# A two-layer hybrid trunk on one core: the FFN's last groups by token tile, and the recurrence's gating in two halves

## The chip, the cores and the metric

One core of a Trainium2 chip runs the whole forward pass in a single launch. The metric is the device time in microseconds. Three runs of the kernel before took 1617.69, 1618.31 and 1624.5 us; the median is 1618.31 us. Five engines work from queues of their own, each strictly in order, and meet only at semaphores: TensorE (PE, matmuls and transposes), VectorE (DVE), ScalarE (ACT), GpSimd (POOL) and SyncE (SP, which issues the weight DMAs).

## The reference, cut to what matters

256 tokens of width 1024 pass through two layers. Layer 0 is an attention and a dense SwiGLU of width 2816 (the FFN below); layer 1 is a gated linear recurrence with 8 heads and a mixture of 8 experts of which each token takes 2. Every sub-layer is wrapped in a modulation whose vectors come from a conditioning input, and in a LayerNorm:

```python
mods = einsum('bd,ldm->lbm', silu(c), ada_w) + ada_b[:, None, :]
for i in range(DEPTH):
    shift_m, scale_m, gate_m, shift_f, scale_f, gate_f = split(mods[i], 6)
    u = x * (1 + scale_m) + shift_m
    y = moba_mixer(u, ...) if i % 2 == 0 else hgrn2_mixer(u, ...)
    x = layer_norm(ALPHA * x + (1 + gate_m) * y, ...)
    u = x * (1 + scale_f) + shift_f
    y = (silu(u @ w_gate) * (u @ w_up)) @ w_down if i % 2 == 0 else moe_swiglu(u, ...)
    x = layer_norm(ALPHA * x + (1 + gate_f) * y, ...)
```

In the recurrence, after the heads: `o = o * rsqrt(mean(o**2, per head) + eps) * norm_w * silu(g)`, then `o @ w_out`.

## The kernel before, in words

All matrices are f32. Each weight is read from HBM in parts of 128 partitions x 2048 elements (1 MB). A part is split in two: ScalarE writes the high half w_hi (L608), VectorE the rest w_lo (L1565), and TensorE multiplies three times (L994 to L996): high by high, high by low, low by high. The left sides are split in the same way (l_hi, l_lo; hf_hi, hf_lo in the FFN). So a product of 128 tokens by 512 columns over a depth of 1024 is 24 matmuls, over half the depth 12.

The list RAW (plan_stream, L67) is the order in which SyncE issues the parts; six raw buffers are free again when VectorE has read them, in the order of RAW. The four buffers of split parts are free when TensorE has used them (`used`, L402). VectorE and ScalarE make the parts where the code says `splits.ahead(unit, more)`: all up to so many parts behind that unit.

The unit "ada" j is a block of 512 columns of the modulation weights. It is not split: VectorE multiplies it by the conditioning vector, four operations for each of its two parts (ada_part, L1568, operations at L1579 and L1585), and when one of these parts stands ahead of a weight part in RAW, before_experts (L1598) does it ahead of that part's low half. TensorE adds up the partitions (add_partitions, L1057), and VectorE reads the sums (ada_read).

The tokens are two tiles of 128, t = 0 and 1. The FFN runs in groups g = 0 to 5 of 512 columns, the last of 256. In each, gate(g, t) and up(g, t) are products, ScalarE takes silu, VectorE multiplies (make_h, L1820), TensorE turns the result (turn_h), ScalarE and VectorE split it (L745, L1830), and down(g, t) adds to the four output banks Y_B, two of each tile. TensorE does gate(g, 0), down(g-1, 1), gate(g, 1), up(g, 0), turn, up(g, 1), down(g, 0), turn; two ada units lie in each group from 1 to 4.

A LayerNorm of tile t is, on VectorE: gated (bank times gate row, L1653), residual (L1666), variance (L1673 on), a square root on ScalarE, and normalized (L1684), which writes x_t. The gate row is a modulation vector on all partitions: TensorE multiplies ones by a diagonal matrix (gate_row_product, L1077, L1081), ScalarE copies it out (take_gate_row, L654). Then TensorE turns x_t in two groups of four blocks (turn_x, L1068, L1054), ScalarE applies the modulation and makes l_hi (split_left, L633 and L639), and VectorE makes l_lo (L1619). GpSimd meanwhile finishes x in place, with the LayerNorm's weights, in four operations (whole_x, L569 and L571), released when the turns are in.

The recurrence has 16 products, items 0 to 15 (REC_ITEMS): columns u of tile t. After items 1 to 8 TensorE turns the item before (turn_stage), and VectorE copies it from the bank (L1883). Then, in the loop over the heads (L1265 on TensorE, L1920 on VectorE), TensorE makes scores and states, VectorE masks the scores and scans the states, and TensorE adds up the output in Y_B. After the loop ScalarE copies and squares the output, VectorE takes the mean of the squares and multiplies by its root and by silu(g) (L1942 to L1954), TensorE turns it, and it is split as the left side of the output product, "rwo" 0 and 1.

## Time and profile before

| | |
|---|---|
| median of 3 runs | 1618.31 us (1617.69 to 1624.5) |
| the profiled execution | 1621.49 us, of which the span of its instructions is 1619.5 us |
| TensorE busy | 1506.1 us, 93% |
| VectorE busy | 1324.9 us, 82% |
| ScalarE busy | 993.2 us, 61% |
| GpSimd busy | 42.6 us, 3% |
| mean granted TensorE clock | 0.971 |

The profile is of one execution. TensorE's busy time counts a matmul from its start to its modelled end, and matmuls overlap. "Idle before" names what ended a wait. Times within the span are counted from its start.

### The profile page before, as it was taken

The page shows a single profiled execution, that of the slowest core. Times are in us where ns is not written, and L with a number is a line of the kernel's source. Part 1 is how long each engine was busy: PE and PEld are TensorE (multiplying, and loading weights), DVE is VectorE, ACT ScalarE, POOL GpSimd, SP SyncE. Part 2 cuts the span into 40 slices and gives each one's busy share as a digit, 9 for nine tenths or more (in the row PEclk, how much of TensorE's full clock was granted, in tenths as well). Part 3 has the DMA queues.
Part 4 walks back from the last instruction along what each step waited for, and adds up shares of the span by engine and source line. Part 5 has one row for each costly group of instructions (what it writes and reads, how often), then busy time and mean ns, then how long its engine had stood idle before and what let it go on. Part 6 is the DMA issues. An engine that isn't in the chain of part 4 may idle for free.

```text
span 1619.5 us, 17540 instructions
## 1 busy us (share of the span) xinstructions
PE 1506.1 (93%) x7059; PEld 1243.1 (77%) x7060; DVE 1324.9 (82%) x1198; ACT 993.2 (61%) x894; POOL 42.6 (3%) x46
## 2 busy tenths in 40 slices
PE   2897999998898789999999999999999999999995
PEld 2675778887677677888888888888888888888874
DVE  6885788776568689888888888888888988988996
ACT  2544543344447337777777777777777777777772
POOL 0000200001100003000000000000000000000000
PEclk9999999999898789999999999999999999999997
DMA  9891678876357148999999999999999999999990
GB/s 345 309 317 71 208 241 321 306 237 220 109 176 264 30 176 289 388 359 359 383 348 355 366 347 362 359 345 365 360 352 355 364 357 346 358 366 351 367 360 31
DMA packets 163195, 482.65 MB, mean 298 GB/s; under 512 B 8876, under 2 KB 11020, under 8 KB 163108
## 3 DMA queue, kind: packets, MB, share of 16 engines
q1 hardware_dynamic: 160644, 477.23, 80.6%
q10 hardware_dynamic: 2464, 4.23, 0.8%
q8 instruction: 58, 0.95, 0.2%
q14 instruction: 29, 0.24, 0.0%
HBM read 480.38 MB, written 1.05 MB: 297 GB/s over the span
## 4 chain that ended last, share of the span: by engine, by line
PE 54%; DVE 6%; issue 1%; ACT 1%; DVEq 0%; ACTq 0%
PE bank L994 17%; PE bank L996 17%; PE bank L995 17%; DVE w_lo L1565 4%; PE bank L1054 1%; ACT w_hi L600 1%; PE bank L1352 1%; PE bank L1358 0%; DVE tok L2107 0%; PE bank L1359 0%; DVE hf_lo L1830 0%; DVE stat L1673 0%; DVE y_t L1666 0%; DVE y_t L1653 0%; DVE arena L2045 0%
## 5 line engine op out<-in xcount | busy, mean ns | idle before, releaser
L1565 DVE TENSOR_TENSOR w_lo<-raw,w_hi 128x2048 fp32r<-128x2048 f32 (+1 forms) x407 | 922.9, 2295 | 111.3 <-ACT w_hi L600 86.8
L600 ACT ACTIVATE w_hi<-raw 128x2048 fp32r<-128x2048 f32 x336 | 639.8, 1918 | 173.6 <-PE bank L996 173.3
L994 PE MATMUL bank<-w_hi,l_hi 128*128 128x512 f32 (+1 forms) x1376 | 547.7, 398 | 25.4 <-DVE w_lo L1565 8.2
L996 PE MATMUL bank<-w_hi,l_lo 128*128 128x512 f32 (+1 forms) x1376 | 538.1, 391 | 0.0
L995 PE MATMUL bank<-w_lo,l_hi 128*128 128x512 f32 (+1 forms) x1376 | 537.2, 390 | 0.0
L994 PEld LDWEIGHTS bank<-w_hi,l_hi 128*128 128x128 f32 x1376 | 261.9, 190 | 81.3 <-issue 15.7
L996 PEld LDWEIGHTS bank<-w_hi,l_lo 128*128 128x128 f32 x1376 | 261.2, 190 | 55.5
L995 PEld LDWEIGHTS bank<-w_lo,l_hi 128*128 128x128 f32 x1376 | 262.1, 190 | 51.3 <-issue 0.2
L994 PE MATMUL bank<-w_hi,hf_hi 128*128 128x512 f32 x536 | 212.5, 396 | 3.7 <-DVE hf_lo L1830 3.3
L996 PE MATMUL bank<-w_hi,hf_lo 128*128 128x512 f32 x536 | 210.3, 392 | 0.0
L995 PE MATMUL bank<-w_lo,hf_hi 128*128 128x512 f32 x536 | 210.0, 392 | 0.0
L608 ACT ACTIVATE w_hi<-raw 128x2048 fp32r<-128x2048 f32 (+1 forms) x71 | 131.0, 1863 | 85.0 <-PE bank L996 54.5
L1585 DVE SCALAR_TENSOR_TENSOR acc<-raw,ccol,acc 128x512 f32<-128x512 f32 x168 | 126.2, 751 | 5.8
L994 PEld LDWEIGHTS bank<-w_hi,hf_hi 128*128 128x128 f32 x536 | 101.5, 189 | 27.2 <-DVE hf_lo L1830 6.5
L996 PEld LDWEIGHTS bank<-w_hi,hf_lo 128*128 128x128 f32 x536 | 101.4, 189 | 21.8
L995 PEld LDWEIGHTS bank<-w_lo,hf_hi 128*128 128x128 f32 x536 | 101.6, 189 | 20.8
L745 ACT ACTIVATE hf_hi<-bank 128x512 fp32r<-128x512 f32 (+1 forms) x68 | 40.3, 592 | 113.9 <-PE bank L1054 59.8
L1830 DVE TENSOR_TENSOR hf_lo<-bank,hf_hi 128x512 fp32r<-128x512 f32 (+1 forms) x68 | 46.0, 677 | 19.1 <-ACT hf_hi L745 19.1
L652 ACT ACTIVATE tok<-bank 128x512 f32<-128x512 f32 x36 | 20.9, 596 | 65.2 <-PE bank L996 56.6
L1054 PE MATMUL bank<-ident,tok 128*128 128x128 f32 x304 | 46.9, 281 | 11.7 <-DVE tok L1954 7.9
L1054 PEld LDWEIGHTS bank<-ident,tok 128*128 128x128 f32 x304 | 38.3, 144 | 21.6 <-DVE tok L1954 8.5
L875 ACT ACTIVATE big_a<-bank,modf 128x128 f32<-128x128 f32 x64 | 24.1, 458 | 28.0 <-PE bank L1352 23.0
(244 smaller groups left out, 789.0 us busy)
## 6 DMA issues: line engine op xcount, KB each, us to landing
raw<-in_moe_w_gate SPq DMA_DIRECT2D x112, 1024.0 KB, 7.2
raw<-in_moe_w_up SPq DMA_DIRECT2D x112, 1024.0 KB, 7.3
raw<-in_moe_w_down SPq DMA_DIRECT2D x112, 1024.0 KB, 7.3
raw<-in_ada_w SPq DMA_DIRECT2D x48, 1024.0 KB, 6.4
raw<-in_rec_w_in SPq DMA_DIRECT2D x16, 1024.0 KB, 5.8
raw<-in_attn_w_in SPq DMA_DIRECT2D x12, 1024.0 KB, 7.0
raw<-in_ffn_w_down SPq DMA_DIRECT2D x11, 1024.0 KB, 4.9
raw<-in_ffn_w_gate SPq DMA_DIRECT2D x10, 1024.0 KB, 5.2
```

What stands on the lines that cost most here:

```text
L600: act.activation(w_hi[:, m % SPLITS, :], raw[:, raw_i % SLOTS, :], ACT.Copy).then_inc(hi_ready, 1)
L608: act.activation(w_hi[:, m % SPLITS, 0:n], raw[:, i % SLOTS, 0:n], ACT.Copy).then_inc(hi_ready, 1)
L652: act.activation(dst, b[:, 0:dst.free_size()], func, **kw).then_inc(pair_free, 1)
L745: act.activation(hf_hi[:, 0:width // P, :].rearrange("p k s -> p (k s)"), TURN_B[:, 0:width], ACT.Copy).then_inc(ready, 1)
L875: ins = act.activation(temp_flat[:, k * P:(k + 1) * P], bank[:, j * P:(j + 1) * P], ACT.Identity, scale=modf[:, 2, 0, k:k + 1], bias=modf[ ...
L994: pe.matmul(dst, hi, w_hi_k, start=start, stop=False)
L995: pe.matmul(dst, hi, w_lo_k, start=False, stop=False)
L996: return pe.matmul(dst, lo, w_hi_k, start=False, stop=stop)
L1054: ins = pe.transpose(dst[:, j * P:(j + 1) * P], ins_of(j), ident[:])
L1565: dve.tensor_tensor(w_lo[:, m % SPLITS, 0:n], raw[:, raw_i % SLOTS, 0:n], w_hi[:, m % SPLITS, 0:n].bitcast(F32), ALU.subtract).then_inc(ra ...
L1585: ins = dve.scalar_tensor_tensor(out=dst, in0=w[:, k, :], scalar=ccol[:, kk:kk + 1], in1=dst, op0=ALU.mult, op1=ALU.add)
L1830: dve.tensor_tensor(hf_lo[:, 0:width // P, :].rearrange("p k s -> p (k s)"), TURN_B[:, 0:width], hf_hi[:, 0:width // P, :].rearrange("p k ...
```

## The change

1. FFN. Groups 0 to 3 are as before. Groups 4 and 5 are run in one sequence in which tile 0 is complete earlier. The gate and up weights of group 5 (256 columns) come as one part each. The gate row of this LayerNorm is made in group 3. A second pair of buffers (hf2) holds the left side of down(4, 1).
2. The turns of x_t ahead of the FFN and of the recurrence write the banks Y_B in place of the two banks of the products (turn_z); whole_x is released by gate(0, 1) in the FFN, and by recurrence item 3.
3. ada 19 and ada 20 move from the FFN's end and the recurrence's end to stand between the parts of rec 2 and rec 3.
4. Gating after the heads: heads 0 to 3 are squared and gated inside the loop over the heads (mean_square, gate_heads), heads 4 to 7 behind it. The output product runs the first half of its depth, heads 0 to 3, for all four banks, then the second half.

```diff
-ADA_IN_FFN = [[10], [11, 12], [13, 14], [15, 16], [17, 18], [19]]
-ADA_LATE = 20
+ADA_IN_FFN = [[10], [11, 12], [13, 14], [15, 16], [17, 18], []]
+ADA_LATE = 21
...
+    return 1 if unit[0] in ("gate", "up", "down") and unit[1] == len(FGROUPS) - 1 else 2
...
+for h in range(2):
+    for i in range(2):
+        RAW.insert(RAW.index((("rec", 2 + i), h)), (("ada", ADA_LATE - 2 + i), h))
+i = RAW.index((("rwo", 0), 1))
+RAW[i], RAW[i + 1] = RAW[i + 1], RAW[i]
...
-            whole_x(0, x_t, early_rows, [(pair_full, PAIR_AT["mod1"] + 2 * (t + 1)) for t in range(NT)])
-            whole_x(1, x_t, early_rows, ((pair_full, PAIR_AT["mod2a"] + 2), (pair_full, PAIR_AT["mod2b"] + 2)))
+            whole_x(0, x_t, early_rows, [(gate_full, NT)] * NT)
+            whole_x(1, x_t, early_rows, [(pair_full, rec_at(3) + 1)] * NT)
...  (TensorE)
+            def turn_z(stage, t):
+                pe.wait_ge(z_ready, NT * (stage - 1) + t + 1)
+                for half in range(2):
+                    turn_four(Y_B[2 * t + half], lambda j: x_t[:, t, (4 * half + j) * P:(4 * half + j + 1) * P])\
+                        .then_inc(zturn_full, 1)
...
+                if g == 3:
+                    pe.wait_ge(silu_ready, NT * g + 1)
+                    gate_row_product(1)
+                    pe.wait_ge(pair_free, PAIR_AT["gate_row1"] + 1)
                 gate(g, 1)
...
+            g = last_g - 1
+            gate(g, 0)
+            down(g - 1, 1)
+            add_partitions(ADA_IN_FFN[g][0])
+            gate(g, 1)
+            up(g, 0)
+            add_partitions(ADA_IN_FFN[g][1])
+            turn_h(g, 0)
+            up(g, 1)
             gate(last_g, 0)
-            down(last_g - 1, 1)
-            add_partitions(ADA_IN_FFN[last_g][0])
+            down(g, 0)
+            gate(last_g, 1)
+            pe.wait_ge(h_ready, NT * g + 2)
             up(last_g, 0)
-            gate(last_g, 1)
             turn_h(last_g, 0)
-            pe.wait_ge(silu_ready, steps)
-            gate_row_product(1)
+            up(last_g, 1)
+            turn_h(g, 1)
             down(last_g, 0)
-            pe.wait_ge(pair_free, PAIR_AT["gate_row1"] + 2)
-            up(last_g, 1)
             turn_h(last_g, 1)
-            turn_x(2, [0])
+            down(g, 1, (hf2_hi, hf2_lo))
             down(last_g, 1)
+            turn_z(2, 0)
...
             for i, (u, t) in enumerate(REC_ITEMS):
-                product(claim(), ("rec", u), t).then_inc(pair_full, 1)
-                if i == 0:
-                    turn_x(2, [1])
+                b = claim()
+                half_product(b, ("rec", u), t, 0)
+                if i == 1:
+                    turn_z(2, 1)
+                half_product(b, ("rec", u), t, 1).then_inc(pair_full, 1)
                 if 1 <= i <= 4 * NT:
                     turn_stage(i - 1)
+                if i in (4, 7):
+                    add_partitions(ADA_LATE - (2 if i == 4 else 1))
...  (in the loop over the heads, ahead of the last head's output)
+                if i == NH:
+                    turn_o(0, 0)
...
+            turn_o(1, 0)
+            for u in range(2):
+                pe.wait_ge(sq_ready, 2 * (u + 1))
+                pe.wait_ge(o_ready, 2 * (u + 1))
+                for t in range(NT):
+                    half_product(Y_B[2 * t + u], ("rwo", u), t, 0)
+            for t in range(NT):
+                turn_o(t, 1)
             gate_row_product(2)
+            for t in range(NT):
+                for u in range(2):
+                    half_product(Y_B[2 * t + u], ("rwo", u), t, 1).then_inc(y_full, 1)
+                if t == 0:
+                    add_partitions(ADA_LATE + 2)
+            turn_z(3, 0)
...  (VectorE, the FFN's end)
+            splits.ahead(("up", g), 1)
+            make_h(g, 0)
+            turned_low(NT * g + 1, W, hf_hi_ready, hf_ready)
             splits.ahead(("up", last_g), 0)
+            make_h(g, 1)
+            splits.ahead(("up", last_g), 1)
+            splits.ahead(("up", last_g), 2)
             make_h(last_g, 0)
+            turned_low(NT * g + 2, width, hf_hi_ready, hf_ready)
+            splits.ahead(("down", last_g), 0)
+            make_h(last_g, 1)
+            turned_low(NT * g + 3, W, hf_hi_ready, hf_ready, (hf2_hi, hf2_lo))
+            splits.ahead(("down", last_g), 1)
+            turned_low(NT * g + 4, width, hf_hi_ready, hf_ready)
             gated(1, 0)
             residual(1, 0)
             variance(0)
             normalized(1, 0)
             splits.ahead(("down", last_g), 2)
-            left_lows(8, [0])
+            left_low(0, 0, 9)
             gated(1, 1)
             residual(1, 1)
+            left_low(0, 1, 10)
             variance(1)
+            normalized(1, 1)
             splits.ahead(("rec", 1), 0)
-            normalized(1, 1)
             left_lows(8, [1])
...  (VectorE, the heads)
+            def gate_heads(half, t):
+                hs, cs = slice(4 * half, 4 * half + 4), slice(half * W, (half + 1) * W)
+                dve.wait_ge(rms_ready, 2 * half + t + 1)
+                step(dve.reciprocal(rms[:, t, 0, hs], rms[:, t, 1, hs]))
...
+                step(dve.tensor_tensor(heads, heads, rms[:, t, 0, hs].unsqueeze(2).to_broadcast([P, 4, HD]), ALU.mult))
+                settled()
+                dve.tensor_tensor(tok[:, t, cs], tok[:, t, cs], y_t[:, t, cs], ALU.mult).then_inc(o_gated, 1)
             for h in range(NH):
+                if h == 6:
+                    gate_heads(0, 0)
+                if h == 7:
+                    gate_heads(0, 1)
...
+                if h == 4:
+                    mean_square(0)
+            splits.ahead(("rwo", 1), 0)
+            left_low(0, 0, 13)
+            left_low(1, 0, 14)
             make_diag(2)
+            mean_square(1)
+            gate_heads(1, 0)
+            gate_heads(1, 1)
+            ada_part(ADA_LATE + 2, 0)
+            left_low(0, 1, 15)
+            left_low(1, 1, 16)
+            ada_part(ADA_LATE + 2, 1)
```

VectorE's loop over the recurrence's items is unchanged: before items 2 and 3 it makes the first and the second part of rec 2, before item 4 both parts of rec 3, each time behind the copy of the item before, and now with the ada part that stands ahead of it. mean_square reduces the squares of four heads of both tiles. ScalarE's queue follows: Square ahead of Copy for each half, the roots inside the loop, and the split of the first half ahead of the second half's squares.

## Rows read from the trace of the kernel before

**Rows 1.** Stretches: us; busy of PE, PEld, DVE, ACT, POOL; clock, DMA share, GB/s.
```profile
384.80:427.80 43.00, 29.73 (x120) 22.93 (x121) 31.77 (x31) 21.41 (x36) 12.29 (x4) 0.80 0.40 136
427.80:475.70 47.90, 47.69 (x225) 38.83 (x223) 23.38 (x24) 22.01 (x18) 0.00 (x0) 1.00 0.39 132
...
544.70:608.80 64.10, 49.31 (x232) 39.85 (x233) 52.06 (x124) 29.43 (x58) 0.00 (x0) 0.81 0.34 116
608.80:1619.00 1010.20, 990.71 (x4560) 819.86 (x4560) 883.06 (x549) 730.87 (x540) 16.17 (x4) 0.99 0.93 344
```
**Rows 2.** Waits of TensorE, 380 to 430 us: total, times, longest.
```profile
PE bank L1054 <- DVE x_t L1684: 9.9, 2, 6.5
```
**Rows 3.** Waits of TensorE, 520 to 612 us.
```profile
PE bank L1054 <- DVE tok L1954: 7.9, 2, 7.2
```
**Rows 4.** Waits of TensorE, 185 to 230 us.
```profile
PE bank L994 <- DVE l_lo L1619: 6.4, 2, 3.6
```
**Rows 5.** Stretches as in rows 1, of single steps on TensorE.
```profile
368.93:372.04 3.11, 3.11 (x28) 3.11 (x27) 2.13 (x4) 0.60 (x1) 0.00 (x0) 1.00 0.90 337
428.02:433.76 5.74, 5.74 (x29) 4.71 (x28) 0.69 (x1) 2.36 (x2) 0.00 (x0) 1.00 0.01 3
343.92:344.88 0.96, 0.96 (x10) 0.95 (x9) 0.96 (x1) 0.70 (x1) 0.00 (x0) 1.00 1.03 410
385.45:387.43 1.98, 1.98 (x4) 0.67 (x4) 1.98 (x2) 1.95 (x4) 0.00 (x0) 1.00 0.47 173
439.87:446.12 6.25, 6.04 (x29) 4.63 (x28) 2.89 (x2) 4.11 (x3) 0.00 (x0) 1.00 0.54 185
556.69:564.20 7.51, 7.51 (x27) 6.08 (x26) 4.63 (x7) 4.93 (x11) 0.00 (x0) 0.75 0.07 4
534.05:536.36 2.31, 2.31 (x26) 1.90 (x25) 1.43 (x5) 0.33 (x1) 0.00 (x0) 1.00 0.00 0
524.89:529.16 4.27, 4.27 (x25) 3.42 (x24) 2.41 (x7) 0.00 (x0) 0.00 (x0) 0.50 0.89 330
```
**Rows 6.** Timeline of VectorE, 385 to 424 us: start, us, line, what, idle before.
```profile
391.00 1.29 DVE L1653 TENSOR_TENSOR y_t<-bank,tok 128x512 f32<-128x512 f32 x2 [3.15 <-PE bank L996]
...
397.33 0.81 DVE L1684 TENSOR_SCALAR x_t<-y_t,stat 128x1024 f32<-128x1024 f32 x1
398.06 4.49 DVE L1565 TENSOR_TENSOR w_lo<-raw,w_hi 128x2048 fp32r<-128x2048 f32 x2
```
**Rows 7.** Timeline of VectorE, 182 to 206 us.
```profile
185.11 1.29 DVE L1653 TENSOR_TENSOR y_t<-bank,tok 128x512 f32<-128x512 f32 x2 [1.80 <-PE bank L996]
...
202.88 2.60 DVE L1619 TENSOR_TENSOR l_lo<-big_a,l_hi 128x512 fp32r<-128x512 f32 x2
...
205.92 0.75 DVE L1585 SCALAR_TENSOR_TENSOR acc<-raw,ccol,acc 128x512 f32<-128x512 f32 x1
```
**Rows 8.** Timeline of ScalarE, 383 to 424 us.
```profile
399.41 1.51 ACT L633 ACTIVATE big_a<-bank,modf 128x128 f32<-128x128 f32 x4 [2.31 <-PE bank L1054]
400.95 0.63 ACT L639 ACTIVATE l_hi<-big_a 128x512 fp32r<-128x512 f32 x1
```
**Rows 9.** Timeline of GpSimd.
```profile
185.62 2.35 POOL L571 TENSOR_TENSOR x_t<-x_t,tok 128x1024 f32<-128x1024 f32 x1
...
202.00 2.34 POOL L571 TENSOR_TENSOR x_t<-x_t,tok 128x1024 f32<-128x1024 f32 x1
...
615.96 4.33 POOL L571 TENSOR_TENSOR tok<-tok,big_a 128x1024 f32<-128x1024 f32 x1
```
**Rows 10.** Timeline of VectorE, 610 to 632 us.
```profile
615.18 18.31 DVE L1565 TENSOR_TENSOR w_lo<-raw,w_hi 128x2048 fp32r<-128x2048 f32 x5 [1.55 <-ACT w_hi L600]
```
**Rows 11.** Timeline of VectorE, 545 to 594 us.
```profile
549.31 1.22 DVE L1952 TENSOR_TENSOR tok<-tok,rms 128x1024 f32<-128x1024 f32 x1
...
587.36 1.28 DVE L1653 TENSOR_TENSOR y_t<-bank,tok 128x512 f32<-128x512 f32 x2
...
592.38 0.81 DVE L1684 TENSOR_SCALAR x_t<-y_t,stat 128x1024 f32<-128x1024 f32 x1
```

More of the change, by code:

```diff
@@ L367, in raw_source @@
                 lo, n = a * W, W
-            return columns(w, lo, n)[:, 4 * h:4 * h + 4, :], 4 * n
+            k = KD // parts_of(unit)
+            return columns(w, lo, n)[:, k * h:k * h + k, :], k * n
         def columns(w, lo, n):
@@ L413, in used @@
                 return y_full, (4 if kind == "rwo" else 0) + NT + a + 1
+            if kind == "down" and a == len(FGROUPS) - 2:
+                return down_done, NT * (a + 2) - 1
             return {"gate": gate_full, "up": up_full, "down": down_done}[kind], NT * (a + 1)
@@ L757, in _ @@
                     load_ln_rows(0, 1)
+                if g == 3:
+                    splits.ahead(("gate", g), 2)
+                    take_gate_row()
                 splits.ahead(("gate", g), 3)
@@ L772, in _ @@
             modulate_folded(1, 0)
+            splits.ahead(("rec", 1), -1)
+            deviation(1, 1)
             splits.ahead(("rec", 1), 0)
-            deviation(1, 1)
             for i, (u, t) in enumerate(REC_ITEMS):
@@ L1012, in wide_part, with whole_part @@
                 return ins
+            def whole_part(dst, unit, t, n):
+                if t == 0:
+                    pe.wait_ge(raw_used, RAW_AT[unit, 0] + 1)
+                whi, wlo = chunks(SPLIT_AT[unit, 0], KD, n)
+                ts = slice(t * P, (t + 1) * P)
+                for k in range(KD):
+                    ins = three_passes(dst[:, 0:n], l_hi[:, k, ts], l_lo[:, k, ts], whi[:, k, :], wlo[:, k, :],
+                                       start=(k == 0), stop=(k == KD - 1))
+                return ins
             def half_product(dst, unit, t, h, n=W):
                 if unit in LEFTS:
-                    pe.wait_ge(l_lo_ready, 4 * LEFTS.index(unit) + 2 * t + h + 1)
+                    pe.wait_ge(l_lo_ready, 4 * LEFTS.index(unit) + (2 * h + t if unit == ("rwo", 0) else 2 * t + h) + 1)
                 if t == 0:
@@ L1027, in product, with down_part @@
             def product(dst, unit, t, n=W):
+                if parts_of(unit) == 1:
+                    return whole_part(dst, unit, t, n)
                 half_product(dst, unit, t, 0, n)
                 return half_product(dst, unit, t, 1, n)
-            def down_part(banks, k0, m, start, stop):
+            def down_part(banks, k0, m, start, stop, left=(hf_hi, hf_lo)):
                 whi, wlo = chunks(m, 2, D)
@@ L1101, in _ @@
                 add_partitions(a)
-            turn_x(0, [1])
+            turn_x([1])
             def project_qkv(u):
@@ L1210, in _ @@
             turn_h(0, 1)
-            last_g = len(FGROUPS) - 1
-            for g in range(1, last_g):
+            for g in range(1, last_g - 1):
                 gate(g, 0)
```

222 lines of the change are left out of this document (113 added, 109 removed).

## The prediction

> **What bounds the kernel now.** I read the stretches of the span first [rows 1]. From 608.8 us to the end TensorE is busy for 990.71 of 1010.20 us: the experts are bound by matmuls, and no line of theirs changes. So the change is decided before 608.8 us, and a microsecond saved there moves everything behind it forward. The reader is to see three kinds of stretch: 384.8 to 427.8 us (end of the FFN, first recurrence products), where TensorE is busy for 29.73 of 43.00 us at a clock of 0.80; 427.8 to 475.7 us (recurrence products), where it is full (47.69 of 47.90); and 544.7 to 608.8 us (gating, output product, router), 49.31 of 64.10 us. Then I read TensorE's waits in the thin stretches. At the FFN's end two waits for x_t, the normalized rows, cost 9.9 us, one of them 6.5 us [rows 2]. Before the output product the wait for the gated heads costs 7.9 us [rows 3]. At the FFN's start two waits for l_lo cost 6.4 us [rows 4].
>
> **Prices.** 24 matmuls of 512 columns take 5.74 us, of 256 columns 3.11 us; one add_partitions 0.96 us; a gate row product 1.98 us [rows 5]. The same 24 wide matmuls took 7.51 us where the granted clock was 0.75, between its levels of 1.2 and 2.4 GHz: a stall that lowers the clock costs some 1.8 us more. A weight part's low half takes VectorE 2.25 us (4.49 for two) [rows 6]. An ada part is four operations of about 0.75 us [rows 7], say 3.0 us.
>
> **1, the FFN's end (gain 13.5 us).** I follow the new order on the time axis of before, from the end of up(4,1) at 363.3 us. TensorE then has gate(5,0) 3.1, down(4,0) 5.6, gate(5,1) 3.1, up(5,0) 3.1, turn 0.4, up(5,1) 3.1, turns 1.0, down(5,0) 2.8, down(4,1) 5.6, down(5,1) 2.8: 30.6 us, less some 0.1 us by which each follows into the tail of the one before, with one new wait of 0.6 us for the product h(5,0), which now stands right behind up(5,0). It ends at 393.7 us. Token tile 0 is complete when down(5,0) ends, at 385.2 us, so 8.5 us of matmuls of tile 1 cover its normalization. VectorE starts on it at 389.3 us only, as the first rec part and the last low half stand ahead of it (2.25 + 0.4, behind a ScalarE table load). The chain from gated to the end of normalized took 391.00 to 398.14 us before [rows 6]; without the two FFN operations that stood inside it (0.8 us, and their waits) it takes 5.6 us, to 394.9. TensorE turns the tile (1.1 us), ScalarE needs 0.6 + 1.5 + 0.6 us to the split [rows 8], VectorE 0.7: the first rec product starts at 398.6 us. Its second half ends at 404.6. The next needs the low halves of rec 1, which stand behind tile 1's whole chain on VectorE and come at 406.9 us. It takes 5.7 us and holds tile 1's turns (1.1): item 2 starts at 413.7. Two stalls of over 2 us may lower the clock for a part of item 0; I add 0.8: 414.5, where before it started at 428.0 [rows 5]. Ends: 14.3 us with no clock lost; 11 us with the clock low for both products. The SyncE queue issues four DMAs fewer up to here (groups of 256 columns come whole, ada 19 goes later); nothing waits for them.
>
> **2, the gate row in group 3 (cost 2.0 us).** It moves into a stretch where TensorE never waits. Its 1.98 us count in full; ScalarE's copy of the first half ends with the second product, so the next gate waits about 0.1 us. Ends: 1.98 and, if ScalarE is held by its split, 3.
>
> **3, ada 19 and 20 among the recurrence products (cost 16.3 us).** Here the change takes back what step 1 gave. The four parts more are no matter for the DMAs, whose share is 0.39 in that stretch [rows 1], but for VectorE. VectorE now has, between its copies for items 1 to 4, an ada part ahead of each of rec 2's and rec 3's four parts, in the order of the DMAs. After the copy of item 2 (426.6 us) it owes ada 19's second part, 3.2 us with its read, and a low half, 2.25, so rec 2's second half is ready at 432.0, while TensorE wants it 2.8 us after item 4's start, at 428.4: a wait of 3.6 us, where before item 4 lost 0.5 (6.25 against 5.74 [rows 5]). Moreover GpSimd's four operations on x_t are released by item 3, so they start at 425.5 us, with this work. Of what an operation of GpSimd does to VectorE there are two kinds of row. Beside L571 (202.00 to 204.34 us) two l_lo, whose inputs both lie in SBUF, took 2.60 us, and beside that of 185.62 us two of gated's, which read a bank, took 1.29 [rows 7, 9]. In 615.18 to 631.29 us five low halves took 18.31 us in place of 11.3, and GpSimd's own operations 4.33 in place of 2.34 [rows 9, 10]: they take turns, and each operation of GpSimd holds VectorE for up to 2.25 us. No row shows SCALAR_TENSOR_TENSOR of ada beside GpSimd. It reads two SBUF tensors, so the nearest row is the low half's, and I take the full price: 4 x 2.25, less 1.2 that the copy from the bank hides: 7.8 us. The other end is nothing for the ada operations and 0.6 us for the low half. So item 4 waits 11.6 us. Over the old item 4 that is 11.1; the clock falls after such a wait, 1.5; two add_partitions 1.9; rec 3's second half, behind two ada parts and two low halves (10.6 us of VectorE against 8.8 of TensorE), another 1.85. Sum 16.3.
>
> The Trainium skill, "SBUF — State Buffer", section "Who interferes with whom", says that a VectorE instruction with two SBUF inputs and a GpSimd instruction that reads SBUF lock each other out for the whole instruction. That covers ada's operation, which no row here shows; by that rule step 3 is 16.3 us, without it 8.9.
>
> **4, the FFN's start (cost 1.5 us).** GpSimd's first four operations move from beside the l_lo to behind gate(0,1). The l_lo then take 0.7 us each: the two waits of 6.4 us [rows 4] shrink by 2.8, and the second no longer lowers the clock (1.8): 4.6 us gained by the end of gate(0,1), 207.7 us. From there GpSimd takes turns with ada 10 and three low halves, 9 us, and VectorE is full: down(0,0) waits 1.85 and 1.1 us, the turn of h(0,1) 2.4, and the clock may fall (1.7). gate(1,0) ends at 231.2 to 232.9, before at 230.55. I take +1.5; with ada unhindered it is -1.9, with no hindrance at all -4.6.
>
> **5, the heads and the output product (gain 6.2 us).** The loop costs TensorE 2.31 us a head at full clock [rows 5] and VectorE some 1.5. The new work in it: two reductions with their wait 1.35 us late, gate_heads of half the size of L1952's 1.22 us, twice 0.65 + 0.2 each [rows 11], so 1.6: the loop ends 2.85 us later, at 547.5. But the output product's first halves start at 549.3 (before 556.7), 48 matmuls, 10.95 us, beside the second half's gating, which ends at 557.2. Then come four-block turns, ScalarE's split with the gate row between (to 564.5), the second halves 11.4 and one add_partitions: y of tile 0 at 570, of tile 1 at 576.4. VectorE has one ada unit less (6 us). Its gated for tile 1 waits for make_diag at 580.4; the chain behind it to x_t took 587.36 to 593.20 [rows 11], 5.84 us: 586.3, a gain of 7.0. If the clock is low for one stretch at the start of the first halves, 5.2. I take 6.2.
>
> **The sum:** 1.5 + 2.0 - 13.5 + 16.3 - 6.2 = +0.1 us on the profiled execution's 1621.49 us (span 1619.5). That execution lies 3.2 us over the median of the runs, 1618.31, so I predict 1618.5 us.
>
> **Rivals.**
> A, the forecast: GpSimd and ada take turns. For it: five low halves in 18.31 us [rows 10]. Its own range, by the ends of steps 1, 4 and 5 and the clock: 1611 to 1626.
> B, ada is not held, only the low halves are: step 3 is 8.9, step 4 is -1.9, the sum -10.7: 1607.6 us. For it: gated kept its 0.65 us each beside GpSimd. Against it: that one reads a bank.
> C, slower: VectorE's gating between heads 5, 6 and 7 breaks TensorE's run into pieces, the clock falls there, and from head 6 on the loop pays 4.27 us a head in place of 2.31 [rows 5], three heads 5.9; the first two first halves then cost 1.8 more each: 9.5 on top of A, 1628 us. It decides from the point where the waits in the loop lower the clock. Against it: they are 0.75 to 0.9 us each by the sum, and item 4's wait of 0.5 us left the clock at 1.00 [rows 5]; for it: the heads' matmuls are small, and the first of them ran at 0.50.
>
> **Chances.** A measurement of this kernel can tell about 0.5%, 8 us, from no change. A has 0.52 (0.08 of it faster than that, 0.37 within, 0.07 slower), B 0.28 (0.23 faster, 0.05 within), C 0.15 (0.11 slower, 0.04 within), what I have not thought of 0.05 (0.02, 0.01, 0.02). So faster 0.33, within 0.47, slower 0.20. The range 1604 to 1627 us holds A, nearly all of B and the lighter half of C.
>
> **What would show it.** Step 1: item 2 of the recurrence starts some 13 us earlier against the end of up(4,1). Step 2: no wait over 0.5 us in group 3. Step 3: one TensorE wait of about 11 us for w_lo in rec 2, ada operations of over 2 us, GpSimd's four in place of 2.3 us from item 3 on; a wait of 4 us and ada operations of 0.75 show B. Step 4: waits for w_lo and h in group 0. Step 5: output product's first matmul 2 us behind the loop, and x_t of tile 1 6 us earlier against the loop's start; a clock of 0.5 in the last heads shows C. The sum is wrong above all if GpSimd's turns do not fall on ada 19, or if the DVE queue has more room there than I read.

## The result, and the profile after

The changed kernel takes 1614.22 us (median of 20 runs, 1608.47 to 1621.15), the kernel before beside it 1621.46 us (20 runs): a ratio of 0.9962, 95% interval 0.9952 to 0.9972, 0.38% faster, some 6 us by the ratio (the two medians lie 7.2 us apart). The forecast was +0.1 us. The time lies inside the range and within 0.5%, but the kernel did get faster. The kernel before now has a median 3.15 us above the 1618.31 us on which the forecast of 1618.5 us stood, so the differences count and not the times. The profiled execution has a span of 1612.0 us in place of 1619.5.

I cut both traces at the same places of TensorE's work: the turn of x_t ahead of the FFN, the ends of gate(1,0) and up(4,1), the starts of recurrence items 2 and 8, of the loop over the heads, and of the experts. First the kernel before (columns as in [rows 1]):

```profile
181.20:230.55 49.35, 42.91 (x190) 34.94 (x190) 38.00 (x39) 23.25 (x32) 10.23 (x4) 0.93 0.64 215
230.55:363.29 132.74, 130.69 (x622) 109.33 (x621) 102.96 (x114) 51.79 (x38) 0.00 (x0) 1.00 0.82 289
363.29:428.02 64.73, 51.29 (x257) 42.09 (x256) 43.22 (x47) 27.32 (x42) 12.29 (x4) 0.87 0.54 187
428.02:464.07 36.05, 35.84 (x171) 29.30 (x170) 17.34 (x12) 15.75 (x14) 0.00 (x0) 1.00 0.38 127
464.07:522.59 58.52, 51.24 (x231) 41.68 (x229) 47.60 (x51) 41.13 (x55) 0.34 (x1) 0.94 0.64 224
522.59:608.76 86.17, 71.12 (x423) 57.59 (x425) 64.36 (x160) 30.92 (x60) 0.00 (x0) 0.82 0.33 114
```

The same stretches of the changed kernel, and its experts, which answer to the last row of [rows 1]:

```profile
181.20:229.43 48.23, 42.24 (x190) 33.67 (x190) 40.84 (x36) 23.27 (x32) 15.88 (x4) 0.96 0.64 206
229.43:363.70 134.27, 132.66 (x626) 110.00 (x626) 103.95 (x116) 53.74 (x40) 0.00 (x0) 1.00 0.84 302
363.70:413.58 49.88, 44.65 (x246) 37.82 (x244) 30.38 (x34) 24.25 (x36) 0.00 (x0) 0.97 0.49 168
413.58:465.37 51.79, 40.01 (x187) 32.52 (x186) 36.91 (x32) 17.72 (x17) 10.51 (x4) 0.90 0.51 178
465.37:522.22 56.85, 49.56 (x230) 40.55 (x230) 47.00 (x52) 40.32 (x55) 0.35 (x1) 0.96 0.63 223
522.22:602.04 79.82, 70.32 (x417) 57.39 (x417) 59.23 (x160) 30.00 (x61) 0.00 (x0) 0.83 0.29 97
602.04:1611.50 1009.46, 990.30 (x4560) 819.35 (x4560) 884.37 (x549) 731.81 (x541) 15.73 (x4) 0.99 0.93 345
```

The differences of the lengths are the steps, one below the other:

| stretch | step | forecast | measured |
|---|---|---|---|
| FFN's start | 4 | +1.5 | -1.1 |
| groups 1 to 4 | 2 | +2.0 | +1.5 |
| FFN's end, items 0 and 1 | 1 | -13.5 | -14.9 |
| items 2 to 7 | 3 | +16.3 | +15.7 |
| items 8 to 15 | none | 0 | -1.7 |
| heads to router | 5 | -6.2 | -6.4 |
| experts and the end | none | 0 | -0.8 |

The third and fourth rows are the reading of this case: two terms of 15 us that cancel. In the fourth, TensorE's busy time grew by only 4 us while the stretch grew by 16. Its waits, 412 to 466 us:

```profile
PE bank L1041 <- DVE w_lo L1651: 11.8, 2, 10.3
```

The longest is item 4's. VectorE has nothing but work in that time; its timeline from 425 us on, and GpSimd's (columns as in [rows 6]):

```profile
425.71 0.69 DVE L1976 COPY big_a<-bank 128x512 f32<-128x512 f32 x1 [0.27 <-PE bank L1114]
426.31 0.15 DVE L1681 TENSOR_TENSOR modc<-bank,bias_c 128x4 f32<-128x4 f32 x1
426.38 10.21 DVE L1671 SCALAR_TENSOR_TENSOR acc<-raw,ccol,acc 128x512 f32<-128x512 f32 x4
436.52 2.28 DVE L1651 TENSOR_TENSOR w_lo<-raw,w_hi 128x2048 fp32r<-128x2048 f32 x1
```

```profile
425.38 2.41 POOL L589 TENSOR_TENSOR x_t<-x_t,tok 128x1024 f32<-128x1024 f32 x1 [201.21 <-PE bank L1043]
427.87 2.67 POOL L591 TENSOR_TENSOR x_t<-x_t,tok 128x1024 f32<-128x1024 f32 x1
430.50 2.80 POOL L589 TENSOR_TENSOR x_t<-x_t,tok 128x1024 f32<-128x1024 f32 x1
433.38 2.67 POOL L591 TENSOR_TENSOR x_t<-x_t,tok 128x1024 f32<-128x1024 f32 x1
```

Four operations of ada 19 beside four of GpSimd: 10.21 us, where four alone take 3.11 (ada 20's, at 449.98 us of the same trace). The waits at the other places: 364 to 414 us, where [rows 2] had 9.9 us for x_t,

```profile
PE bank L1041 <- issue: 2.7, 1, 2.7
PE bank L1041 <- DVE w_lo L1651: 1.2, 2, 0.9
PE bank L1114 <- DVE x_t L1770: 0.8, 1, 0.8
```

(The first of these, for which the view names no releaser, is item 0's wait; VectorE's l_lo for it ended at 398.47 us, 0.1 us before item 0 started.)

185 to 230 us, where [rows 4] had 6.4 us for l_lo,

```profile
PE bank L1041 <- DVE l_lo L1705: 3.6, 2, 2.0
PE bank L1240 <- DVE tok L1910: 2.0, 1, 2.0
PE bank L1041 <- DVE w_lo L1651: 0.4, 1, 0.4
```

and 520 to 603 us, where the 7.9 us of [rows 3] for the gated heads have gone and the longest is

```profile
PE bank L1114 <- DVE x_t L1770: 2.6, 1, 2.6
```

### The profile page after: what moved, and what is told of

It reads as the page before. It is cut to its first block, busy times and chain, and to the rows that moved or that the text cites. A ratio compares the mean times of both kernels' runs of the same rounds, so it can differ in the third digit from the quotient of the medians.

```text
span 1612.0 us, 17551 instructions
## 1 busy us (share of the span) xinstructions
PE 1502.1 (93%) x7060; PEld 1240.2 (77%) x7060; DVE 1331.1 (83%) x1206; ACT 993.3 (62%) x894; POOL 46.1 (3%) x46
## 4 chain that ended last, share of the span: by engine, by line
PE 55%; DVE 7%; issue 1%; ACT 1%; DVEq 0%; ACTq 0%
PE bank L1041 17%; PE bank L1043 17%; PE bank L1042 17%; DVE w_lo L1651 4%; PE bank L1114 1%; ACT w_hi L620 1%; PE bank L1438 1%; PE bank L1444 0%; PE bank L1445 0%; DVE tok L2221 0%; DVE hf_lo L1915 0%; DVE stat L1759 0%; DVE y_t L1752 0%; DVE y_t L1739 0%; DVE arena L2159 0%
## 5 line engine op out<-in xcount | busy, mean ns | idle before, releaser
L1651 DVE TENSOR_TENSOR w_lo<-raw,w_hi 128x2048 fp32r<-128x2048 f32 x405 | 931.1, 2327 | 106.8 <-ACT w_hi L620 86.0
L620 ACT ACTIVATE w_hi<-raw 128x2048 fp32r<-128x2048 f32 x336 | 639.5, 1918 | 164.8 <-PE bank L1043 164.7
L1041 PE MATMUL bank<-w_hi,hf_hi 128*128 128x512 f32 x528 | 208.0, 394 | 3.6 <-DVE hf_lo L1915 3.0
L1043 PE MATMUL bank<-w_hi,hf_lo 128*128 128x512 f32 x528 | 206.0, 390 | 0.0
L1042 PE MATMUL bank<-w_lo,hf_hi 128*128 128x512 f32 x528 | 205.5, 389 | 0.0
L628 ACT ACTIVATE w_hi<-raw 128x2048 fp32r<-128x2048 f32 x69 | 130.8, 1911 | 76.9 <-PE bank L1043 43.6
L1671 DVE SCALAR_TENSOR_TENSOR acc<-raw,ccol,acc 128x512 f32<-128x512 f32 x168 | 133.4, 794 | 5.6
```

Source lines behind the costliest of these rows:

```text
L620: act.activation(w_hi[:, m % SPLITS, :], raw[:, raw_i % SLOTS, :], ACT.Copy).then_inc(hi_ready, 1)
L628: act.activation(w_hi[:, m % SPLITS, 0:n], raw[:, i % SLOTS, 0:n], ACT.Copy).then_inc(hi_ready, 1)
L1041: pe.matmul(dst, hi, w_hi_k, start=start, stop=False)
L1042: pe.matmul(dst, hi, w_lo_k, start=False, stop=False)
L1043: return pe.matmul(dst, lo, w_hi_k, start=False, stop=stop)
L1651: dve.tensor_tensor(w_lo[:, m % SPLITS, 0:n], raw[:, raw_i % SLOTS, 0:n], w_hi[:, m % SPLITS, 0:n].bitcast(F32), ALU.subtract).then_inc(ra ...
```

## The experiments

The kernels are the changed one with the edit shown, or with the further edits that are named, and all ratios are to the kernel before, run on the same chip beside them. They say what each step is made of, since the whole is a sum of terms that cancel.

### Step 3: who holds VectorE at item 4

Late GpSimd:

```diff
-whole_x(1, x_t, early_rows, [(pair_full, rec_at(3) + 1)] * NT)
+whole_x(1, x_t, early_rows, [(pair_full, rec_at(6) + 1)] * NT)
```

> GpSimd's four operations on x_t are released by recurrence item 6 in place of item 3, so that ada 19 and 20 are past when they start. Theory (VectorE's ada operations and GpSimd's take turns): ada 19's four SCALAR_TENSOR_TENSOR, 10.21 us in the changed kernel, fall to 3.1 us; item 4's wait for w_lo falls from 10.27 to some 3.3 us (copy and read 0.85, ada 3.1, a low half 2.28 from 425.7 us, wanted at 428.6) and its second twelve matmuls take 2.85 in place of 4.97 us. GpSimd's four now meet the low halves of rec 4 and take 9 us of turns, which item 8 sees by under 1 us. Gain over the changed kernel 7 to 9 us: ratio to the kernel before 0.991 to 0.992. Rival (the wait is for the sum of VectorE's work and the weights' landing, GpSimd's place does not matter): the wait stays over 8 us, the ratio at 0.996. Second rival (the low halves of rec 4 or ScalarE's evictions of items 8 and 9, which wait for GpSimd's end, become the new wait): item 8 or item 10 waits 4 us or more, ratio 0.993 to 0.995.

Measured: 1605.91 us, ratio 0.9903 (0.9886 to 0.9919). Item 4 waits 3.15 us, and ada 19's four operations are back at their own price:

```profile
423.64 3.10 DVE L1671 SCALAR_TENSOR_TENSOR acc<-raw,ccol,acc 128x512 f32<-128x512 f32 x4
426.66 2.28 DVE L1651 TENSOR_TENSOR w_lo<-raw,w_hi 128x2048 fp32r<-128x2048 f32 x1
...
450.25 8.00 DVE L1651 TENSOR_TENSOR w_lo<-raw,w_hi 128x2048 fp32r<-128x2048 f32 x2
```

GpSimd's operations now fall on two low halves, which take 8.00 us (last line) in place of 4.5, and nobody waits for them: TensorE's waits behind them are those of the changed kernel. So some 7 us of the 10.3 are GpSimd's turns. The first rival is out, the second did not appear.

Parts early:

```diff
-splits.ahead(("rec", 1), max(0, i - 1))   # VectorE, items 0 to 3
+splits.ahead(("rec", 1), i)
```

> VectorE makes ada 19 and 20 and the low halves of rec 2 and rec 3 one recurrence item earlier (ahead of the copy of the item before), GpSimd's release stays at item 3. Theory: ada 19's parts run at 416 to 425 us, mostly before GpSimd starts at 425.4, at 0.78 us each; item 4 waits under 1 us for w_lo; GpSimd now takes turns with ada 20 and the low halves of rec 3, and item 6 waits for these, some 2.3 and 2.6 us. Against 10.27 + 1.51 us of waits and 2.1 us of low clock in the changed kernel the gain is 8 to 9 us: ratio 0.990 to 0.992. Rival (the weights' landing or their high halves by ScalarE set the wait): VectorE idles for hi_ready or a transfer, item 4 still waits 5 us or more, ratio 0.994 to 0.997. Rival (the delayed copies of the turned rows hold TensorE's turns): new waits of turn_stage on VectorE's copies of 1 us and more per item.

Measured: 1605.01 us, ratio 0.9898 (0.9882 to 0.9915). Item 4 does not wait. Item 6 waits 1.8 us, and a turn waits 2.8 us for VectorE's copy, which now stands behind ada 20: the second rival's wait, once and not per item.

Both edits together:

> Both edits together: parts one item earlier on VectorE and GpSimd released by item 6. Theory: VectorE's demand for each of rec 2 and rec 3 (ada 5.9, low halves 4.56, copies 1.4 us: 11.9) stands against two items of TensorE (about 12.4 us), so neither item 4 nor item 6 waits more than 1 us in either half; rec 4's low halves take turns with GpSimd. Stretch from item 2 to item 8: 38 to 39.5 us in place of 51.8. Gain over the changed kernel 11 to 13 us: ratio 0.988 to 0.990. Rival (VectorE's queue is too full even alone): item 6 waits 2 us or more, ratio 0.990 to 0.993.

Measured: 1599.67 us, ratio 0.9862 (0.9841 to 0.9883), some 16 us under the changed kernel's 0.9962. Items 2 to 7 take 37.32 us, TensorE busy throughout at full clock:

```profile
413.58:450.90 37.32, 37.32 (x187) 31.16 (x186) 30.47 (x31) 17.62 (x17) 6.77 (x3) 1.00 0.70 234
```

Against 36.05 us before, the two add_partitions that ada 19 and 20 bring (0.96 each, [rows 5]) explain the difference, with item 4's old wait of 0.5 us gone. VectorE's 12 us per pair of items were never too much. Their order and GpSimd's place were the whole of the 14.5 us.

What does a turn cost? ada 19 and 20 on 8 of 512 columns:

```diff
+if a in (ADA_LATE - 2, ADA_LATE - 1):
+    w, dst = w[:, :, 0:8], acc[:, a % 2, 0:8]
```

> ada 19 and 20 keep their transfers, their semaphores and their number of operations, but work on 8 of 512 columns; the modulation sums of the other columns are left out. GpSimd's release stays at item 3. It prices VectorE's columns in step 3. Theory: ada's operations cost under 0.15 us each and the low half of rec 2's second part, which still meets GpSimd, ends at 431 us at most: item 4 waits 2 to 3 us in place of 10.27, item 6 nothing. Gain over the changed kernel 8 to 11 us: ratio 0.989 to 0.991. Rival (the four transfers of ada more, or the slots they hold, set the wait): VectorE waits for raw_filled, item 4 still waits 6 us or more, ratio 0.994 to 0.996.

This kernel leaves out the modulation sums of the other 504 columns. Measured: 1609.71 us, ratio 0.9926 (0.9898 to 0.9954). Item 4 still waits 8.8 us. The theory missed, and of the rival only the long wait came and not its reason: VectorE stands for no transfer, yet its columns cost almost nothing. VectorE, then GpSimd, in this run:

```profile
423.46 8.57 DVE L1673 SCALAR_TENSOR_TENSOR acc<-raw,ccol,acc 128x8 f32<-128x8 f32 x4
431.95 2.28 DVE L1651 TENSOR_TENSOR w_lo<-raw,w_hi 128x2048 fp32r<-128x2048 f32 x1
```

```profile
422.45 2.41 POOL L589 TENSOR_TENSOR x_t<-x_t,tok 128x1024 f32<-128x1024 f32 x1 [201.18 <-PE bank L1043]
424.94 2.35 POOL L591 TENSOR_TENSOR x_t<-x_t,tok 128x1024 f32<-128x1024 f32 x1
```

An operation on 8 columns waits out an operation of GpSimd, 2.14 us each, as one on 512 does (2.55). The price of the meeting is counted in VectorE's operations, not in its elements.

The counterpart, GpSimd's four operations cut into eight of half the width:

```diff
-step(pool.tensor_tensor(out[:, t, :], x_t[:, t, :], rows[0], ALU.mult))
+for h in [slice(0, W), slice(W, D)]:
+    step(pool.tensor_tensor(out[:, t, h], x_t[:, t, h], rows[0][:, h], ALU.mult))   # and so the additions
```

> GpSimd's second four operations on x_t are cut into eight of half the width, released by item 3 as in the changed kernel; the work is the same. Theory (whole operations take turns: an ada operation on 8 columns was held 2.14 us as one on 512 was 2.55): each of ada 19's four operations is held by one half operation, about 1.65 us each in place of 2.55, 6.6 us for the four; the low half behind them is held once more by some 0.95 us; item 4 waits 6.5 to 8 us in place of 10.27, ratio 0.994 to 0.995. Rival (the two engines share bandwidth in proportion to bytes): the four still take about 10 us and the low half grows as well, item 4's wait stays at 10 us or more, ratio 0.996 to 0.998.

Measured: 1610.7 us, ratio 0.992 (0.9891 to 0.9949); item 4 waits 7.0 us.

```profile
428.10 5.88 DVE L1677 SCALAR_TENSOR_TENSOR acc<-raw,ccol,acc 128x512 f32<-128x512 f32 x4
433.90 3.35 DVE L1657 TENSOR_TENSOR w_lo<-raw,w_hi 128x2048 fp32r<-128x2048 f32 x1
```

The same work in smaller pieces holds VectorE less: 1.47 us an operation. Together the two runs fix the mechanism: each VectorE operation waits for the GpSimd operation in progress, whatever its own size. The Trainium skill, "SBUF — State Buffer", section "Who interferes with whom", says that a VectorE instruction with two SBUF inputs contends with a GpSimd instruction that reads SBUF, that the lock between them is exclusive, and that issue order, not the op's shape, decides who blocks; the traces agree, with 2.14 us for 8 columns. The lock is not quite whole: in the changed kernel the eight took 11.2 us (425.38 to 436.59), where one behind the other, at 2.35 and 0.78 us alone, they would take 12.5, so 1.3 us of them overlap.

### Step 4: the FFN's start

The old release of GpSimd's first four:

```diff
-whole_x(0, x_t, early_rows, [(gate_full, NT)] * NT)
+whole_x(0, x_t, early_rows, [(zturn_full, zturn(1, t, 1)) for t in range(NT)])
```

> Undoes one part of step 4 alone: GpSimd's first four operations on x_t are released by the turns of x_t again, as in the kernel before, not by gate(0,1). Read in the trace, from the end of the output product of attention to the end of gate(1,0). Theory (only the place of GpSimd's turns moves; the order of TensorE stays): the two l_lo waits grow from 2.05 + 1.54 to about 6.4 us together, the turn of h(0,1) and gate(1,0) lose their waits of 1.98 and 0.36 us, and the clock falls behind the second l_lo wait (up to 1.8 us); gate(1,0) ends 0.5 to 2.3 us later than in the changed kernel. Rival (the FFN's start got shorter by its own new order, GpSimd's place is worth nothing there): the end moves by less than 0.3 us.

Measured: 1615.56 us in one run. gate(1,0) ends at 230.43 us, 1.0 later (the turn of x_t started at 181.06 us here, at 181.17 in the changed kernel); the only waits from 185 to 230 us are those of [rows 4]:

```profile
PE bank L1041 <- DVE l_lo L1705: 6.5, 2, 3.6
```

So the later release is worth 1.0 us, as the theory said, and that is all of step 4's gain: with the old release this stretch is as long as before. The opposite end, a release by gate(1,0), was put on a kernel with further edits (below), with that kernel beside it:

```diff
-whole_x(0, x_t, early_rows, [(gate_full, NT)] * NT)
+whole_x(0, x_t, early_rows, [(gate_full, NT + 1)] * NT)
```

> As the run before, and GpSimd's first four operations on x_t released by gate(1,0) in place of gate(0,1). Theory (GpSimd's turns fall on group 1, where TensorE has slack of VectorE): the waits of 1.98 us at the turn of h(0,1) and 0.36 us at gate(1,0) go, gate(1,0) ends 2.3 us earlier against the end of gate(0,1) (19.1 us in place of 21.5); the turns cost group 1 under 1 us. Ratio 0.001 lower than the run before. Rival (the turns hit the low halves of group 1 as hard): a wait of 2 us or more in group 1, no difference to the run before.

Measured: 0.9867 (0.9844 to 0.9889), its neighbour 0.9848 (0.9831 to 0.9865). The rival holds: from the first turn of group 0 to the last of group 1 TensorE takes 54.8 us in place of 51.5, though the two ratios' intervals overlap, since the turns now fall on ada 11 and 12 and the low halves behind them:

```profile
221.59 7.24 DVE L1671 SCALAR_TENSOR_TENSOR acc<-raw,ccol,acc 128x512 f32<-128x512 f32 x4
228.76 8.89 DVE L1651 TENSOR_TENSOR w_lo<-raw,w_hi 128x2048 fp32r<-128x2048 f32 x2
```

### Step 5: what gave the 6.35 us

The old heads and the old output product (both passages of the kernel before), the moved ada unit stays moved:

> Undoes step 5 alone: the heads are gated after the loop in one pass and the output product runs tile by tile over its whole depth, as before; the FFN's end, the recurrence items and the ada unit moved forward stay. Theory: the loop ends 1 to 2.5 us earlier, the wait of some 8 us for the gated heads comes back, and from the loop's start to the experts' start it takes 84 to 86.5 us in place of 79.8 (before: 86.2, with one ada unit more on VectorE). Ratio to the kernel before 0.999 to 1.001, against 0.9962 for the changed kernel. Rival (the gain of this stretch comes from the ada unit that left it, not from the halves): 81 us or less, ratio 0.996 to 0.997.

> The old heads and old output product once more, now on the kernel with both edits of the recurrence (late GpSimd, parts one item early), whose ratio is 0.9862. Theory (the halves give nothing at the experts' start, as in the first run of the old heads: 80.0 us from the loop's start against 79.8; the gain of this stretch is the ada unit that left it): 79 to 81 us again, the router's second product at full clock (1.95 us in place of 3.56), ratio 0.985 to 0.9875. Rival (the first run of the old heads had its clock by luck): the second router product takes 3.6 us, the experts start at 83 to 85 us, ratio 0.989 to 0.990.

> The kernel with late GpSimd and parts one item early again, beside the next run on the same chip. From the loop's start to the experts 79.4 to 79.9 us, ratio 0.985 to 0.9875.

> The same with the old heads and the old output product. Theory (the halves are worth what x_t of tile 1 gains, 4 us, less what a lower clock takes of it): 80 to 83 us from the loop's start to the experts, ratio 0.001 to 0.002 above the run before. Rival (the halves are worth nothing in time): ratios equal within 0.0005.

And the halves with VectorE's ada work of two units behind the loop:

```diff
+if a == ADA_LATE + 2:      # the same four operations once more, into a spare tile
+    step(dve.tensor_scalar(spare, w[:, 0, :], ccol[:, 0:1], None, ALU.mult))
+    ...
```

> The changed kernel with VectorE's eight operations of the late ada unit done a second time into a spare tile, 6 us of VectorE behind the loop, as before the change, where two units stood there; the matmuls and transfers of a second unit stay out. Theory A (VectorE is the bound of this stretch, halves or not): tile 1's x_t comes 3 us or more later, the experts start at 83 us or later in place of 79.8, ratio 0.998 to 1.000. Theory B (the halves make room for it, so that the moved unit and the halves are worth the gain once, not twice): the operations fall into VectorE's idle time beside the product's first halves and ScalarE's split, x_t of tile 1 moves by under 1.5 us, the experts start at 79 to 81.5, ratio 0.996 to 0.9975.

Measured, from the loop's start, to the turn of tile 1's x_t, to the experts, and ratio:

| | x_t, tile 1 | experts | ratio |
|---|---|---|---|
| before: old heads, two ada units | 70.7 | 86.2 | 1 |
| old heads, one unit | 66.6 | 80.0 | 0.9962 |
| old heads, one unit, on both edits | 67.2 | 82.6 | 0.9886 |
| the same again | 67.9 | 81.9 | 0.9900 |
| changed kernel: halves, one unit | 62.4 | 79.8 | 0.9962 |
| halves, one unit, both edits | 62.4 | 79.8 | 0.9862 |
| the same again | 67.3 | 83.9 | 0.9883 |
| halves, VectorE's work of two units | 65.3 | 80.6 | 0.9984 |

At x_t of tile 1 the matter is plain: without the halves the unit that left takes 2.7 to 4.1 us off, with them 2.8; the halves take another 4.2 to 5.5. The run of 67.3 is no exception: its loop stayed at half clock for 12 us, the others with halves for 6. Counted from the start of the loop's last head, behind that stretch, the three runs with halves and one unit have x_t at 43.9 us, the three with old heads at 48.3 to 48.9, the kernel before at 52.3; that head itself starts 0.6 us later with the halves (18.6 us against 18.0 where the clock rose alike). At the experts it is blurred. In the changed kernel TensorE then stands 2.6 us for x_t, and router and gathers run at a low clock. That stretch, from the turn to the experts, in the changed kernel:

```profile
584.67:602.04 17.37, 15.43 (x71) 14.80 (x71) 9.28 (x46) 6.07 (x16) 0.00 (x0) 0.56 0.00 1
```

with the old heads:

```profile
583.98:597.37 13.39, 11.46 (x71) 11.07 (x71) 9.15 (x46) 5.94 (x15) 0.00 (x0) 0.75 0.01 2
```

and with the old heads on both edits:

```profile
573.45:588.90 15.45, 11.59 (x70) 10.97 (x71) 9.27 (x47) 6.88 (x17) 0.00 (x0) 0.76 0.00 2
```

Much the same matmuls keep TensorE busy for 15.43, 11.46 or 11.59 us. So the halves' 4 to 5 us shrink on the way. By the ratios they are worth nothing in the first pair (0.9962 both), 0.0024 in the second and 0.0017 in the third, the only pair run side by side on one chip; the intervals, about 0.002 either way, overlap, and by the medians of the third pair the old heads are 1.9 us faster (1599.99 against 1601.87 us). A gain of 0 to 4 us is what the runs support. The run with doubled ada work lies between its two theories: x_t moves 2.8 us, the experts 0.8 (theory B), and the ratio, 0.9984, is in theory A's range. So at the experts the two parts of step 5 stand in for each other: the ada unit alone leaves 80.0 to 82.6 us, the halves with VectorE's work of two units (without the second unit's matmuls and transfers) 80.6, both together 79.8. How the 6.35 us divide between them stays open. Of the expectations, that of the first run with the old heads missed (its rival's 81 us or less came), the second lies between theory and rival, the repeat of both edits missed by 4 us for its clock, and the last held in the stretch and in the ratio.

Why is x_t of tile 1 not earlier still? VectorE reaches that tile 3.3 us after its product, behind a low half of the experts and a diagonal. Tile 1 first:

```diff
-splits.ahead(("rwo", 1), 2)
 make_diag(3)
 gated(2, 1)
 ...
 pick_first(0)
+splits.ahead(("rwo", 1), 2)
```

> The changed kernel with one edit on VectorE: behind tile 0's normalization the diagonal for the last gate row comes first and tile 1's chain (gated, residual, variance, normalized) follows at once; the low half of the experts' first part, 2.28 us, which stood between, is made behind tile 0's picks. Theory (what the halves of step 5 bring to the end of the output product, 6.7 us, is lost on VectorE, which reaches tile 1 3.3 us late, and then by TensorE's low clock in router and gathers): tile 1's x_t comes 2.2 us earlier, 60.2 us behind the loop's start in place of 62.4; with the clock still low the experts start at 77.5 us, with it at full speed at 73.5 to 75, in place of 79.8. Ratio 0.992 to 0.995. Rival (tile 1's x_t does not decide; ScalarE's weight parts, picks or the experts' weights do): the experts start at 79 us or later, ratio 0.996.

Measured: 1611.48 us, ratio 0.9936 (0.9916 to 0.9956); x_t at 60.3 us, the experts at 77.6, as expected with the clock low. That order on VectorE was a part of what step 5 lost.

### Adding up

The idle time of the recurrence filled: rec 5's low halves ahead of item 7's copy, the first of rec 6 ahead of the exponentials, ScalarE's bank of item 8 ahead of the logarithm, its rec 6 parts ahead of the exponentials. All this stands on top of both edits.

> The kernel with late GpSimd and parts one item early, and besides: VectorE makes rec 5's low halves in its idle 6 us ahead of the copy of item 7 and the first of rec 6 ahead of the wait for ScalarE's exponentials, ScalarE empties item 8's bank ahead of the logarithm and makes rec 6's high halves ahead of its exponentials. Theory (the waits of 1.7 us at item 10 and of 2.4 us at item 12, the second with a lower clock behind it in some executions, are for these low halves and banks): both fall under 0.5 us, from item 8 to the loop's start 53 to 54.5 us in place of some 58.5 in the kernel with the two edits and 56.9 in the changed kernel; ratio 0.9825 to 0.985, against 0.9862 for the two edits alone. Rival (VectorE's chain of scan and exponentials then ends later and the waits move behind item 15): the stretch shortens by less than 1.5 us.

Measured: 1596.86 us, ratio 0.9847 (0.9822 to 0.9872). From item 8 to the loop 56.7 us, where both edits alone had 58.5 and 53 to 54.5 was expected: a miss by 2 us. The two waits, 1.7 and 2.4 us, became three (0.9, 1.7 and 1.0 us): the bank is now free behind ScalarE's exponential, and rec 6's second low half comes behind VectorE's product. Even the 1.8 us are hardly the edit's: the changed kernel, with the two old waits and the clock at 1.00 behind the longer one, takes 56.85 us, and the 58.5 had the low clock told of below. With tile 1 first as well:

> The kernel with the recurrence's edits and the idle time filled (0.9847), and VectorE's order of the run before last (tile 1's chain ahead of the experts' low half) with it. Theory (the gains lie in different stretches and add up): 2 to 6 us less, ratio 0.981 to 0.9835. Rival (the stretch before the experts is bound elsewhere): ratio 0.9845 or more.

Measured: 1597.21 us, ratio 0.9848 (0.9831 to 0.9865). The experts start 76.2 us behind the loop in place of 79.4, but the time does not show it: executions of one kernel differ by more than 3 us. The ratio is its rival's (0.9845 or more). These two have the lowest ratios of the study, 1.5% under the kernel before; their intervals overlap that of both edits alone.

## Why the prediction missed

**Step 4 is the step that failed**, in sign. The first half of it held: the l_lo waits shrank by 2.8 us and gate(0,1) ended at 207.97 us (207.7 forecast), 4.4 us earlier than before (4.6). The failure is in "From there GpSimd takes turns with ada 10 and three low halves". I left ada 10 about where the trace of before had it, from 205.9 us on [rows 7]. But it stands behind the l_lo that I had just moved 2.8 us forward, so it moved too:

```profile
203.16 5.55 DVE L1671 SCALAR_TENSOR_TENSOR acc<-raw,ccol,acc 128x512 f32<-128x512 f32 x7
208.63 4.51 DVE L1651 TENSOR_TENSOR w_lo<-raw,w_hi 128x2048 fp32r<-128x2048 f32 x1
213.06 0.68 DVE L1915 TENSOR_TENSOR hf_lo<-bank,hf_hi 128x512 fp32r<-128x512 f32 x1
213.66 8.27 DVE L1651 TENSOR_TENSOR w_lo<-raw,w_hi 128x2048 fp32r<-128x2048 f32 x2
...
222.46 3.86 DVE L1651 TENSOR_TENSOR w_lo<-raw,w_hi 128x2048 fp32r<-128x2048 f32 x1
```

It was done at 208.7, GpSimd began at 208.13. The turns then fell on four low halves, 7.5 us over their own price, and only the turn of h(0,1) came late (2.0 us, forecast 2.4). The two waits of down(0,0), 2.95 us, and the low clock, 1.7, did not come. The -1.1 us that came are near the -1.9 of "with ada unhindered", but not for that reason: ada 10 had passed, it was not immune. This is read from the trace; no run holds ada 10 back to test it. From gate(0,1) to gate(1,0) I had put 6.1 us more than before (1.5 + 4.6), and it was 3.3: 2.0, 0.4 for a low half, and small breaks between matmuls.

**Step 3** held with its mechanism, that of rival A: item 4 waited 10.27 us (11.6 forecast), GpSimd's operations took 2.4 to 2.8 us, and the stretch grew by 15.7 us. Rival B, with ada unhindered, is out. GpSimd's hold on ada was 7.1 us (10.21 less 3.11), where I had 7.8 for ada and the low half: ada 19 began when GpSimd's first operation had run for 1.0 us, near the 1.2 that I took off, and the operations overlap by 1.3 us in all. The clock took 2.1 us (twelve matmuls in 4.97 us in place of 2.85) where I had 1.5. The 8-column run shows what I had no row for: the price does not hang on the operation's size, so pricing it by a low half of 2.25 us came near by luck: both meet the same GpSimd operations. Two slips of the text changed little: its terms for item 4, 3.6 and 7.8, add up to 11.4 us and not 11.6, and the five low halves of [rows 10] end at 633.49 us, not at 631.29, where the last of them begins.

**Step 1**: 14.9 us in place of 13.5. The walk held to 0.5 us at each point (tile 0's chain from 389.2 us, item 0 at 398.6, item 1 at 406.8, item 2 at 413.6) but one, the end of item 0, at 405.9 in place of 404.6. The 0.8 us that I added for the clock was the mis-sized term: the clock did fall (item 0 took 7.32 us), but item 1 waited for its weights behind it anyway, so that the end of item 0 did not matter.

**Step 2**: 1.5 us in place of 2.0. The gate row took its 1.98 us, and a wait for h of 0.5 us in the same group was absorbed.

**Step 5**: 6.35 us in place of 6.2, and yet not by the account I gave. x_t of tile 1 came 8.2 us earlier, not 7.0, and 1.9 us went back at a low clock before the experts, which I had not counted. The price of the ada unit, "6 us" of VectorE, showed as 2.7 to 4.1 us of path to that x_t.

**Not foreseen**, items 8 to 15: the same wait of 2.40 us ahead of item 12 stands in both kernels, and the 72 matmuls behind it took 18.23 us before and 16.58 after. First before, then after:

```profile
491.00:509.23 18.23, 18.23 (x75) 14.88 (x75) 17.70 (x17) 12.56 (x22) 0.00 (x0) 0.91 0.91 303
```

```profile
492.28:508.86 16.58, 16.58 (x75) 13.76 (x75) 16.19 (x15) 12.58 (x22) 0.00 (x0) 1.00 0.91 320
```

That is no work of the change: in twelve executions of the other kernels, all with a wait of 2.35 to 2.40 us there, the 72 matmuls took 16.6 us eight times and 18.2 us four times. Without these 1.7 us the two profiled executions differ by 5.8, near the 6 us of the ratio.

Rival C fell: the second half of the loop, from 534 us on, ran at a clock of 1.00 with waits of 0.5 to 0.7 us.

The sum was off by 7.6 us (+0.1 forecast, -7.5 in the profiled executions) since all of these lean one way: 2.6 from step 4, 1.4 from step 1, 1.0 from steps 2 and 3, 0.1 from step 5, and 1.7 and 0.8 from the two stretches that I had put at nothing, items 8 to 15 and the experts. With step 4 right the forecast would have been some -2.5 us: its sign is that step's error, the rest of its size is the others'. Where two terms of 15 us cancel, an error of a tenth in either is a fifth of the verdict.

## What to carry to other kernels

When a step is moved forward on an engine, move everything behind it in the queue before you look for collisions: the collision that you price may have passed. When VectorE and GpSimd both read SBUF, count the VectorE operations that meet GpSimd's, and price each by the length of a GpSimd operation, not by its own elements: place GpSimd's work beside VectorE work that has slack, or cut GpSimd's operations into smaller ones. And do not stop where the gain of one edit is eaten by another: here the loss of 15 us was an order of two queues, and two edits of one line each took 14.5 us of it back.

## What the hardware showed

- A VectorE operation with 8 columns waits as long for GpSimd as one with 512: 2.14 us against an operation of 2.35.
- TENSOR_SCALAR, which reads one SBUF tensor and a column of factors, is held too; the Trainium skill, "SBUF — State Buffer", section "Who interferes with whom", lists tensor_scalar among the instructions that can take the port pair shared with GpSimd, and the trace agrees. In the run with the parts early, the first operation of ada 20, 0.48 us alone, took 2.04 us beside GpSimd, while the copy from a bank just ahead of it kept its 0.68 us:

```profile
422.13 0.68 DVE L1976 COPY big_a<-bank 128x512 f32<-128x512 f32 x1
422.73 2.04 DVE L1665 TENSOR_SCALAR acc<-raw,ccol 128x512 f32<-128x512 f32 x1
```

- The clock at one place of one program differs between executions: the first 12 us of the loop over the heads ran at a mean clock of 0.74 in the first profiled execution of the kernel with both edits, as in the changed kernel, and at 0.50 in its second, whose last head started 4.8 us later. The turn of x_t, before which all these kernels do the same work, starts at 175.9 to 182.0 us: the executions already lie up to 6 us apart there.
